# Expert weights in runs of 8 KB: a new order of rows in a mixture-of-experts stage

## The chip, the cores and the metric

The kernel runs on one core of one Trainium2 chip. The time is device microseconds from the start to the end of one execution, lower is better. Timed before the change: 954.18 us, the median of three runs (953.59 to 954.2). The profile is of one execution of the same program.

## The reference, cut to what matters

One step of a hybrid backbone for 640 tokens of 1024 features (512 latent tokens, 128 context tokens), all in 32-bit floats. A mixer (convolution and attention branches) comes first; then each token goes to two of 32 experts:

```
def block(x, cond, lw, rope, ctx_ckv, ctx_krope):
    ...
    x = x + gate1 * y
    h = rmsnorm(x, lw['norm2']) * (1 + scale2) + shift2
    x = x + gate2 * hier_moe(h, lw)
...
    a = jnp.einsum('td,edf->tef', t, lw['w_up'])
    g = jnp.einsum('td,edf->tef', t, lw['w_gate'])
    act = jax.nn.silu(g) * a * combine[:, :, None]
    out = jnp.einsum('tef,efd->td', act, lw['w_down'])
```

`w_up` and `w_gate` are 1024 x 256 for each expert, `w_down` is 256 x 1024, so an expert has three matrices of 1 MB. `combine` is zero for all but the two chosen experts of a token, so the kernel computes only those.

## The kernel before, in words

The program is written out engine by engine, with semaphores between the engines. The mixer takes the first 600 us or so. Then `add_y` (VectorE) adds the mixer's output to the tokens `x1` in ten pieces (two halves of the features, five blocks of 128 tokens), and for each block `row_gain` and `row_shift` make the normed rows: `h2_rows = x1 * gain2`, then `h2_rows * (1/rms) + shift2`. GpSimd's queue stores each block of rows to the DRAM tensor `h2_rows`. VectorE works in the order add_y(1,0), add_y(1,1), row 0, add_y(1,2), row 1, add_y(1,3), row 2, row 3, add_y(1,4), row 4; then it scales the router's logits and builds the routing: who goes where, the lists of token rows, and the order of the experts by size. The router reads `x1` and not the stored rows.

The expert stage works in tiles of 64 slots. A tile belongs to one expert; an expert with more than 64 tokens has several. Here there are 37 tiles, 35 in a fixed order (a few places in it hold two or three tiles for the largest experts) and two more in a loop. For a tile:

- GpSimd gathers 128 half rows of 512 features by a list (`gather`, L628): partitions 0 to 63 hold the first halves of 64 tokens, partitions 64 to 127 the second halves (`xg`).
- TensorE transposes it in four steps (`turn`, L802), taking every fourth column, so that partition q of step k holds feature 4q + k of a half; ScalarE copies the result to `xgT`.
- `up` (L814) multiplies it by up and gate of the expert: for each half h and step k two matmuls of 64 x 256 side by side, 32 instructions in all as the trace counts them.
- ScalarE takes the silu of the gate, VectorE the product (`act_v`, 64 x 256), TensorE turns `act_v` around in two transposes (`act_turn`, L821), VectorE copies it to `actT`.
- `down` (L833) multiplies by `w_down`; VectorE weights the result, and GpSimd's queue scatters the rows (L644).

TensorE's order in a tile is up(d), turn(d+1), down(d-1), act_turn(d).

The weights lie in six buffers for up and gate (`w_ug`, 128 partitions x 2 x 2 halves x 4 x 256) and six for down (`w_dn`, 128 x 2 x 1024). They are loaded by SP's queue alone, 96 loads of 1 MB, in the order that `sp_moe` writes out. Up and gate of experts 0 to 3 and down of 0 to 2 are issued ahead of the routing. All others wait for VectorE's expert numbers (`ranked`), and from the seventh expert on for a free buffer: `s_ug` and `s_dn` of the tile that was the last to use it. In `load_ug` a partition p gets, for each half h, the four rows 512h + 4p to 512h + 4p + 3: two runs of 4 KB in DRAM. In `load_down` it gets rows p and 128 + p: two runs of 4 KB.

Of the kernel before, what the change touches and what calls it, by code (L numbers as in the profile page):

```python
# [16 lines left out]
ALU = mybir.AluOpType  # L17
# [8 lines left out]
P = 128  # L26
# [28 lines left out]
SL = 64  # L55
# [88 lines left out]
def build(nc, io):  # L144
# [19 lines left out]
    ident = cst[:, K_ID:K_ID + P]  # L164
# [3 lines left out]
    stat = sb("stat", [P, 96])  # L168
# [85 lines left out]
    gain2 = sb("gain2", [P, 2, D], scope=p6)  # L254
    shift2 = sb("shift2", [P, 2, D], scope=p6)
# [11 lines left out]
    act_v = [sb(f"act_v{i}", [SL, DE]) for i in range(2)]  # L267
# [36 lines left out]
    x1 = sb("x1", [P, NT, D])  # L304
# [3 lines left out]
    w_dn = [sb("w_dn0", [P, 2, D])]  # L308
    sq2 = sb("sq2", [P, D])
    p7 = ExitStack()  # L310
    w_ug = [sb(f"w_ug{i}", [P, 2, 2, 4, DE], scope=p7) for i in range(2)] + ug_late[0:2]
# [11 lines left out]
    h2_rows = h2s + h2p  # L323
# [10 lines left out]
    bank = [pair[i // 2][:, i % 2 * 512:(i % 2 + 1) * 512] for i in range(8)]  # L334
# [33 lines left out]
    s_h2g = sem("h2_rows_rdy")  # L368
# [19 lines left out]
    ug_in, dn_in = ([sem(f"{n}{i}") for i in range(RING)] for n in ("up_gate_in", "down_in"))  # L388
# [40 lines left out]
    stream = [0, 0, 0, 0, 1]  # L429
# [34 lines left out]
    def nth(j0, d):  # L464

        return j0 + (d + 1)
# [6 lines left out]
    def wait_alone(eng, sem_, value):  # L473


        eng.wait_ge(sem_, value)
        if not isinstance(value, int):
            eng.sem_inc(turns[eng])
# [22 lines left out]
    def sp_moe(sp):  # L501
        def mod_row(st, part):

            return MODW[part].rearrange("(g r) c -> r g c", g=4)[st].partition_broadcast(P)

        def quarters(t):
            return t.rearrange("p (g c) -> p g c", g=4)

        def load_ug(ex, r):
            for n, w in enumerate((io["w_up"], io["w_gate"])):  # L510
                sp.dma_start(w_ug[r][:, n], w[0][bass.ds(ex, 1)].rearrange("a (h p k) c -> p (a h) k c", h=2, p=P)
                             ).then_inc(ug_in[r], 16)

        def load_down(ex, r):
            sp.dma_start(w_dn[r][:, :, :], io["w_down"][0][bass.ds(ex, 1)].rearrange("a (f p) c -> p (a f) c", p=P)
                         ).then_inc(dn_in[r], 16)

        load_ug(0, 0)

        sp.wait_ge(lo_done, N_MIX + 3)  # L520
        for st in range(2):
            sp.dma_start(quarters(gain2[:, st, :]), mod_row(st, 2)).then_inc(s_n2, 16)
        sp.dma_start(norm2_b[:, :], io["norm2"].partition_broadcast(P)).then_inc(s_n2, 16)
        for st in range(2):
            sp.dma_start(quarters(shift2[:, st, :]), mod_row(st, 1)).then_inc(s_sh2, 16)
        load_ug(1, 1)
        sp.wait_ge(piece_used, N_MIX + 3)
        for p in range(2, PRE):
            load_ug(p, p)

        sp.wait_ge(s_mixe, 2 * NT)
        load_down(0, 0)
        sp.wait_ge(s_h2g, NT)
        for st in range(2):
            for h in range(2):
                sp.dma_start(gate2[h * SL:(h + 1) * SL, st, :].rearrange("p (g c) -> p g c", g=2),
                             MODW[3].rearrange("(g r) c -> g r c", g=4)[2 * h:2 * h + 2, st].partition_broadcast(SL)
                             ).then_inc(s_g2, 16)
        sp.wait_ge(s_lg, NT)
        for p in range(1, PRE - 1):  # L540
            load_down(p, p)

        def ranked(p):
            return sp.value_load(expert_i[0:1, ORDER[p]:ORDER[p] + 1], min_val=0, max_val=NE - 1)

        sp.wait_ge(s_extra, RANKED)
        ex4 = ranked(PRE)
        load_ug(ex4, 4)
        ex5 = ranked(PRE + 1)
        load_ug(ex5, 5)  # L550
        rows_stored(sp)
        load_down(ex4, 4)
        ex6 = ranked(PRE + 2)
        sp.wait_ge(s_ug, LAST[0] + 1)
        load_ug(ex6, 0)
        sp.wait_ge(s_rdy, 3)
        load_down(3, 3)
        load_down(ex5, 5)
        sp.wait_ge(s_dn, LAST[0] + 1)
        load_down(ex6, 0)  # L560
        for p in range(RING + 1, HEAD):
            ex = ranked(p)
            sp.wait_ge(s_ug, LAST[p - RING] + 1)
            load_ug(ex, p % RING)
            sp.wait_ge(s_dn, LAST[p - RING] + 1)
            load_down(ex, p % RING)
        X = extra_of(sp)
        with sp.Fori(S + 1, X + (S + 1), 2) as j0:
            for d in range(-1, 1):
                ex = sp.value_load(expert_i[0:1, label_of(j0, d)], min_val=0, max_val=NE - 1)  # L570
                free = sp.value_load(wait_i[0:1, bass.ds(j0 + (d - S), 1)], min_val=1, max_val=S + X_MAX)
                wait_alone(sp, s_ug, free)
                load_ug(ex, slot_of(j0, d))
                wait_alone(sp, s_dn, free)
                load_down(ex, slot_of(j0, d))

        J = X + (S - 1)
        wait_alone(sp, s_ug, nth(J, 0))
        wait_alone(sp, s_dn, nth(J, 0))
        sp.dma_start(fn_b[:, :], io["final_norm"].partition_broadcast(P)).then_inc(s_fn, 16)  # L580
        for p in range(2):
            sp.wait_ge(sct[p], nth_dma(J, -p))
        for i in range(NT):
            sp.dma_start(ya[i][:, :, :], YD[2 * i * P:2 * (i + 1) * P, :].rearrange("(h p) c -> p h c", h=2)  # L584
                         ).then_inc(x_in[i], 16)
        for i in range(NT):
            store(sp, i)
        sp.wait_ge(y_out[0], 16 * 3)
        sp.wait_ge(y_out[1], 16 * 2)
        sp.wait_ge(s_latw, 32)  # L590
# [150 lines left out]
    def pe_moe(pe):  # L741
        pe.wait_ge(s_route, MASK)
        pe.wait_ge(s_tri, 3)
        for i in range(NT):
            for j in range(i):
                pe.matmul(bank[1][:, i * NE:(i + 1) * NE], one_b[:, :], mask[:, j, :], start=(j == 0), stop=False)
            x = pe.matmul(bank[1][:, i * NE:(i + 1) * NE], tri_b[:, :], mask[:, i, :], start=(i == 0), stop=True)
# [3 lines left out]
        for j in range(NT):  # L751
            x = pe.matmul(bank[2][0:NE, NE:NE + 1], mask[:, j, :], one_b[:, 0:1], start=(j == 0), stop=(j == NT - 1))
# [16 lines left out]
        for n in range(2 * NT):  # L769
            x = pe.transpose(bank[3 + n // 4][0:NE, n % 4 * P:(n % 4 + 1) * P], hot[:, n // NT, n % NT, :], ident)  # L770
# [4 lines left out]
        for n in range(2 * NT):  # L775
            x = pe.matmul(bank[6][:, 2 * n:2 * n + 2], hot_t[:, n, :], tab_b[:, :], start=True, stop=True)
# [3 lines left out]
        for a, z, col in ((NE, EXT, one_b[0:NE, 0:1]), (EXT, last, col_b[0:NE, 1:2])):  # L780
            x = pe.matmul(bank[7][0:1, a:z], col, rows_b[:, a:z], start=True, stop=True)
# [35 lines left out]

        def act_turn(j0, d):
            wait_alone(pe, s_act, nth(j0, d))
            for f in range(2):  # L820
                x = pe.transpose(bank[4][:, f * SL:(f + 1) * SL], act_v[d % 2][:, f * P:(f + 1) * P],  # L821
                                 ident[0:SL, 0:SL])
            x.then_inc(s_at, 1)

        def down(j0, d):
# [1037 lines left out]
    def _(dve):  # L1863
# [3 lines left out]
        def link(x):  # L1867

            links[0] += 1
            x.then_inc(dchain, 1)  # L1870
            dve.wait_ge(dchain, base[0] * base[1] + links[0] if base[1] else links[0])
# [55 lines left out]
        for k in range(KD):  # L1927
# [3 lines left out]
            for a, z, s in spans:  # L1931
                x = dve.tensor_scalar(xnT[:, k, a:z], xnT[:, k, a:z], gain1[:, k, s:s + 1], shsc[:, k, s:s + 1],
                                      ALU.mult, ALU.add)
# [24 lines left out]
        for i in range(NT):  # L1958
# [5 lines left out]
                                     in1=qn_b[:, :], op0=ALU.mult, op1=ALU.mult)  # L1964
            dve.scalar_tensor_tensor(out=lat[:, i, QL:QL + KVL], in0=b[:, QL:QL + KVL],
                                     scalar=stat[:, 37 + i:38 + i], in1=kvn_b[:, :], op0=ALU.mult, op1=ALU.mult)
            if i < NTS:
                x = rope(halfview(lat[:, i:i + 1, QL + KVL:LAT], 1),
                         halfview(b[:, QL + KVL:LAT].unsqueeze(1), 1), i, 1)
# [12 lines left out]
        for i in range(NT):  # L1982
# [3 lines left out]
            for c in range(2):  # L1986
                src = v3(bank[q_bank[i % 2][c]], 4, QK)
                dst = qtok[i % 2][:, 4 * c:4 * c + 4, :]
                if i < NTS:
                    dve.tensor_copy(dst[:, :, 0:NOPE], src[:, :, 0:NOPE])  # L1990
                    x = rope(halfview(dst[:, :, NOPE:QK], 4), halfview(src[:, :, NOPE:QK], 4), i, 4)
                    link(x)
                else:
                    x = link(dve.tensor_copy(dst, src))
# [137 lines left out]
        def add_y(c, i):  # L2132
# [5 lines left out]
            link(dve.tensor_mul(y, y, gate1[:, stream[i], cs]))  # L2138
            dve.tensor_add(x1[:, i, cs], x1[:, i, cs], y).then_inc(s_mixe, 1)

        def row_gain(i):
            dve.wait_ge(s_mixe, NT + i + 1)
            if i == 0:
                dve.wait_ge(s_n2, 49)
            if i == 4:
                dve.wait_ge(s_n2, 50)
                dve.wait_ge(h2_w[0], 16)
            link(dve.tensor_mul(h2_rows[i % 4][:, :], x1[:, i, :], gain2[:, stream[i], :]))

        def row_shift(i):  # L2150
            dve.wait_ge(s_rms2, i + 1)
            link(dve.reciprocal(stat[:, 64 + i:65 + i], stat[:, R2 + 8 + i:R2 + 9 + i]))
            if i == 0:
                dve.wait_ge(s_sh2, 32)
            dve.scalar_tensor_tensor(out=h2_rows[i % 4][:, :], in0=h2_rows[i % 4][:, :], scalar=stat[:, 64 + i:65 + i],
                                     in1=shift2[:, stream[i], :], op0=ALU.mult, op1=ALU.add).then_inc(s_h2g, 1)

        dve.wait_ge(s_g1, 32)
        for i in range(NT):
# [66 lines left out]
```

## Time and profile before

| | |
|---|---|
| timed, median of 3 | 954.18 us |
| profiled execution, its span | 953.3 us |
| TensorE busy | 878.3 us (92%) |
| VectorE busy | 412.8 us (43%) |
| ScalarE busy | 277.7 us (29%) |
| GpSimd busy | 111.4 us (12%) |
| DMA | 85967 packets, 198.83 MB, mean 209 GB/s |
| granted TensorE clock, mean | 0.977 of full speed |

The page gives no time of the profiled execution other than its span, from the first to the last instruction. "Busy" is an average over stages that are limited by different things: the slices of the span, 23.8 us each, tell them apart. PE is TensorE's matmuls and PEld its loads of weights; DVE is VectorE, ACT ScalarE, POOL GpSimd, SP SyncE. `L814` is line 814 of the kernel. An arrow `<-` between tensors means "is written from", an arrow in brackets means "was waited for".

### The profile page before, as it was taken

What the parts mean: (1) busy time and instruction counts of PE and PEld (TensorE: products, weight loads), DVE (VectorE), ACT (ScalarE), POOL (GpSimd) and SP (SyncE); (2) the same over time, 40 slices, a digit from 0 to 9 for tenths busy, and PEclk for the clock granted to TensorE, in tenths of its full rate; (3) what the DMA queues carried; (4) which work ended last, traced back from release to release, by engine and by line L of the source; (5) the groups of instructions that cost most, each with busy time, mean ns of one, the idle gap of its engine ahead of it and who ended that gap; (6) DMA issues with size and microseconds to landing.
All of it is one profiled execution on the core that took longest, in us unless ns stands there. A gap on an engine that the chain in (4) does not pass through costs nothing. (4 is left out here: it accounts for less than half of the span.)

```text
span 953.3 us, 14967 instructions
## 1 busy us (share of the span) xinstructions
PE 878.3 (92%) x6016; PEld 693.1 (73%) x6016; DVE 412.8 (43%) x872; ACT 277.7 (29%) x511; POOL 111.4 (12%) x123
## 2 busy tenths in 40 slices
PE   3798888999989999999999999995899999999787
PEld 3587646888789999999999998884555555555442
DVE  1358336545425235252522267538534433443333
ACT  5336835444421302212121222333111111111122
POOL 0000000000000000000000022021232333223230
PEclk9899998999999999999999999997799999999999
DMA  9944593112211222122114222879999999999958
GB/s 329 362 154 164 194 323 101 35 59 66 65 59 53 81 88 88 44 88 88 44 55 166 67 89 64 243 254 336 374 405 406 408 405 406 406 406 404 406 226 330
DMA packets 85967, 198.83 MB, mean 209 GB/s; under 512 B 11384, under 2 KB 43112, under 8 KB 85656
## 3 DMA queue, kind: packets, MB, share of 16 engines
q1 hardware_dynamic: 78088, 181.71, 52.2%
q0 software_dynamic: 7824, 16.36, 4.7%
q8 instruction: 38, 0.62, 0.3%
q14 instruction: 17, 0.14, 0.0%
HBM read 189.30 MB, written 18.17 MB: 218 GB/s over the span
## 5 line engine op out<-in xcount | busy, mean ns | idle before, releaser
L814 PE MATMUL pair<-w_ug,xgT 128*64 128x256 f32 x1184 | 137.5, 385 | 8.3 <-DMA w_ug<-in_w_gate 7.0
L1875 DVE TENSOR_TENSOR lo<-raw,hi 128x2048 fp32r<-128x2048 f32 (+3 forms) x36 | 78.5, 2182 | 114.9 <-ACT hi L1695 114.3
L1695 ACT CAST hi<-raw 128x2048 fp32r<-128x2048 f32 (+3 forms) x36 | 63.3, 1757 | 218.5 <-PE pair L1335 202.1
L814 PEld LDWEIGHTS pair<-w_ug,xgT 128*64 128x64 f32 x1184 | 83.8, 138 | 49.7 <-DMA w_ug<-in_w_gate 7.1
L1333 PE MATMUL pair<-hT,hi 128*128 128x320 f32 x512 | 116.7, 309 | 0.0
L1335 PE MATMUL pair<-hT,lo 128*128 128x320 f32 x512 | 116.7, 309 | 0.0
L1331 PE MATMUL pair<-hT,hi 128*128 128x320 f32 x512 | 116.6, 309 | 0.0
L1331 PEld LDWEIGHTS pair<-hT,hi 128*128 128x128 f32 x512 | 85.6, 188 | 0.2 <-issue 0.2
L1335 PEld LDWEIGHTS pair<-hT,lo 128*128 128x128 f32 x512 | 85.7, 188 | 0.0
L1333 PEld LDWEIGHTS pair<-hT,hi 128*128 128x128 f32 x512 | 85.5, 188 | 0.0
L833 PE MATMUL pair<-w_dn,actT 128*64 128x512 f32 x296 | 71.7, 605 | 1.3 <-issue 0.9
L957 ACT ACTIVATE sa<-pair 64x256 f32<-64x256 f32 x37 | 14.1, 380 | 201.1 <-PE pair L814 201.1
L2002 DVE TENSOR_REDUCE stat<-pair 128x1 f32<-128x640 f32 x32 | 26.4, 824 | 83.0 <-PE pair L1501 83.0
L1324 PE MATMUL pair<-hi,hT 128*128 128x512 f32 (+1 forms) x120 | 48.1, 401 | 8.8 <-DVE hT L1925 6.8
L1135 DVE TENSOR_TENSOR act_v<-pair,sa 64x256 f32<-64x256 f32 x37 | 15.4, 417 | 76.7 <-ACT sa L957 76.7
L1325 PE MATMUL pair<-lo,hT 128*128 128x512 f32 (+1 forms) x120 | 46.6, 388 | 0.0
L1316 POOL TENSOR_TENSOR hT<-merged,hT 128x640 fp32r<-128x640 f32 x5 | 11.3, 2271 | 302.0 <-ACT hT L1853 302.0
L644 POOL DMA_INDIRECT expert_rows<-yo,lists x33 | 33.3, 1008 | 113.7 <-DVE yo L1149 113.7
L1326 PE MATMUL pair<-hi,hT 128*128 128x512 f32 (+1 forms) x120 | 46.5, 387 | 0.0
L628 POOL DMA_INDIRECT xg<-h_rows,lists x37 | 37.5, 1013 | 60.1 <-PE pair L802 49.7
L1324 PE MATMUL pair<-hT,hi 128*128 128x320 f32 x128 | 42.3, 331 | 0.0
L1501 PE MATMUL pair<-kT,qT 96*128 96x320 f32 x128 | 40.2, 438 | 1.7 <-ACT prob L1781 0.9
(345 smaller groups left out, 1412.3 us busy)
## 6 DMA issues: line engine op xcount, KB each, us to landing
w_ug<-in_w_up SPq DMA_DIRECT2D x32, 1024.0 KB, 18.1
w_ug<-in_w_gate SPq DMA_DIRECT2D x32, 1024.0 KB, 20.5
w_dn<-in_w_down SPq DMA_DIRECT2D x32, 1024.0 KB, 20.2
raw<-in_w_in SPq DMA_DIRECT2D x20, 1024.0 KB, 5.3
ada_a<-in_w_ada SPq DMA_DIRECT2D x14, 1024.0 KB, 10.8
ada_b<-in_w_ada SPq DMA_DIRECT2D x8, 1024.0 KB, 11.0
ya<-expert_rows SPq DMA_DIRECT2D x5, 1024.0 KB, 9.2
raw<-in_w_conv_out SPq DMA_DIRECT2D x4, 1024.0 KB, 4.9
```

Source lines behind the costliest of these rows:

```text
L628: pool.indirect_dma_start(out=xg[p][:, :], out_offset=None, in_=h2_half, in_offset=bass.IndirectOffsetOnAxis(ap=at, axis=0), bounds_check= ...
L814: x = pe.matmul(bank[2 + d % 2][g * SL:(g + 1) * SL, 0:DE], xgT[d % 2][:, k, h * SL:(h + 1) * SL], w_ug[r][:, g, h, k, :], start=(n == 0), ...
L833: x = pe.matmul(bank[5 + d % 2][c * SL:(c + 1) * SL, :], actT[d % 2][:, f, :], w_dn[r][:, f, c * HD:(c + 1) * HD], start=(f == 0), stop=(f ...
L1324: pe.matmul(out, st[0], mv[0], start=first, stop=False)
L1325: pe.matmul(out, st[0], mv[1], start=False, stop=False)
L1326: return pe.matmul(out, st[1], mv[0], start=False, stop=last)
L1331: pe.matmul(o, st[0], m[0], start=first, stop=False)
L1333: pe.matmul(o, st[0], m[1], start=False, stop=False)
L1335: x = pe.matmul(o, st[1], m[0], start=False, stop=last)
L1501: x = pe.matmul(bank[2 * (n % 2) + c][:, 0:HALF], qh, kT[:, h, c * HALF:(c + 1) * HALF], start=True, stop=True)
L1695: act.copy(hi[n % 2][:, 0:size], raw[n % 4][:, 0:size]).then_inc(hi_done, 1)
L1875: dve.tensor_sub(lo[n % 2][:, 0:size], raw[n % 4][:, 0:size], hi[n % 2][:, 0:size].bitcast(F32)).then_inc(lo_done, 1)
```

## The change

The run of rows that a partition gets is made contiguous. For up and gate, partition p now gets rows 8p to 8p + 7 (8 KB in DRAM, in one run); the first four serve as half 0 and the last four as half 1. For down it gets rows 2p and 2p + 1 (8 KB in one run). So that features and weights still meet, `row_gain` stores the features of a row in the order (half, q, k) in place of (q, half, k), where feature = 8q + 4 half + k; `row_shift` reads `shift2` in that order too, in two instructions, one for each half; and `act_turn` takes the even columns of `act_v` in its first transpose and the odd ones in its second, in place of the first 128 and the last 128.

```diff
         def load_ug(ex, r):
             for n, w in enumerate((io["w_up"], io["w_gate"])):
-                sp.dma_start(w_ug[r][:, n], w[0][bass.ds(ex, 1)].rearrange("a (h p k) c -> p (a h) k c", h=2, p=P)
-                             ).then_inc(ug_in[r], 16)
+                sp.dma_start(w_ug[r][:, n].rearrange("p h k c -> p (h k c)"),
+                             w[0][bass.ds(ex, 1)].rearrange("a (p i) c -> p (a i c)", p=P)).then_inc(ug_in[r], 16)
 
         def load_down(ex, r):
-            sp.dma_start(w_dn[r][:, :, :], io["w_down"][0][bass.ds(ex, 1)].rearrange("a (f p) c -> p (a f) c", p=P)
-                         ).then_inc(dn_in[r], 16)
+            sp.dma_start(w_dn[r][:, :, :].rearrange("p f c -> p (f c)"),
+                         io["w_down"][0][bass.ds(ex, 1)].rearrange("a (p f) c -> p (a f c)", p=P)).then_inc(dn_in[r], 16)
...
             wait_alone(pe, s_act, nth(j0, d))
+            pairs_of = act_v[d % 2][:, :].rearrange("s (p f) -> s f p", f=2)
             for f in range(2):
-                x = pe.transpose(bank[4][:, f * SL:(f + 1) * SL], act_v[d % 2][:, f * P:(f + 1) * P],
-                                 ident[0:SL, 0:SL])
+                x = pe.transpose(bank[4][:, f * SL:(f + 1) * SL], pairs_of[:, f, :], ident[0:SL, 0:SL])
...
+        def by_fours(row):
+
+            return row.rearrange("p (q h k) -> p h q k", h=2, k=4)
+
+        def in_fours(row):
+            return row.rearrange("p (h q k) -> p h q k", h=2, k=4)
+
         def row_gain(i):
...
-            link(dve.tensor_mul(h2_rows[i % 4][:, :], x1[:, i, :], gain2[:, stream[i], :]))
+            link(dve.tensor_mul(in_fours(h2_rows[i % 4][:, :]), by_fours(x1[:, i, :]), by_fours(gain2[:, stream[i], :])))
 
         def row_shift(i):
...
-            dve.scalar_tensor_tensor(out=h2_rows[i % 4][:, :], in0=h2_rows[i % 4][:, :], scalar=stat[:, 64 + i:65 + i],
-                                     in1=shift2[:, stream[i], :], op0=ALU.mult, op1=ALU.add).then_inc(s_h2g, 1)
+            for h in range(2):
+                rows = in_fours(h2_rows[i % 4][:, :])[:, h]
+                x = dve.scalar_tensor_tensor(out=rows, in0=rows, scalar=stat[:, 64 + i:65 + i],
+                                             in1=by_fours(shift2[:, stream[i], :])[:, h], op0=ALU.mult, op1=ALU.add)
+            x.then_inc(s_h2g, 1)
```

## Rows read from the trace of the kernel before

**Rows 1.** The page, the span in 40 slices: DMA busy tenths, GB/s.

```profile
DMA  9944593112211222122114222879999999999958
GB/s 329 362 154 164 194 323 101 35 59 66 65 59 53 81 88 88 44 88 88 44 55 166 67 89 64 243 254 336 374 405 406 408 405 406 406 406 404 406 226 330
```

**Rows 2.** Windows; after each engine's busy us: TensorE's clock, DMA share, GB/s.

```profile
500.60:505.80 5.20, 5.20 (x37) 5.20 (x36) 2.29 (x1) 0.30 (x1) 0.00 (x0) 1.00 1.01 427
700.00:860.00 160.00, 160.00 (x1152) 86.42 (x1150) 63.91 (x127) 23.64 (x50) 50.23 (x50) 1.00 1.03 406
860.00:900.00 40.00, 34.27 (x240) 17.73 (x236) 13.91 (x29) 5.31 (x11) 11.10 (x11) 1.00 1.03 406
```

**Rows 3.** TensorE in order of time: start us, us, instruction [idle before, releaser].

```profile
855.51 3.67 PE L814 MATMUL pair<-w_ug,xgT 128*64 128x256 f32 x32
...
861.92 3.67 PE L814 MATMUL pair<-w_ug,xgT 128*64 128x256 f32 x32
...
875.98 3.67 PE L814 MATMUL pair<-w_ug,xgT 128*64 128x256 f32 x32 [1.16 <-DMA w_ug<-in_w_gate]
...
917.35 3.67 PE L814 MATMUL pair<-w_ug,xgT 128*64 128x256 f32 x32 [0.49 <-DMA w_ug<-in_w_gate]
```

**Rows 4.** Waits from 860 to 925 us: us in total, times, longest.

```profile
PE pair L814 <- DMA w_ug<-in_w_gate: 7.0, 5, 2.0
```

**Rows 5.** DMA: packets by size, and issues with KB each and us to landing.

```profile
DMA packets 85967, 198.83 MB, mean 209 GB/s; under 512 B 11384, under 2 KB 43112, under 8 KB 85656
...
w_ug<-in_w_up SPq DMA_DIRECT2D x32, 1024.0 KB, 18.1
...
sgm<-gate_rows SPq DMA_DIRECT2D x2, 1280.0 KB, 6.9
```

**Rows 6.** SP's queue in order of time: first load after the routing, and last.

```profile
669.86 0.39 SPq L511 DMA_DIRECT2D w_ug<-in_w_up  x1
...
900.13 1.98 SPq L515 DMA_DIRECT2D w_dn<-in_w_down  x1
```

**Rows 7.** VectorE in order of time around the normed rows.

```profile
640.15 1.28 DVE L2155 SCALAR_TENSOR_TENSOR h2s<-h2s,stat,shift 128x1024 f32<-128x1024 f32 x1
641.35 0.69 DVE L2138 TENSOR_TENSOR pair<-pair,gate 128x512 f32<-128x512 f32 x1
...
651.98 0.69 DVE L2138 TENSOR_TENSOR pair<-pair,gate 128x512 f32<-128x512 f32 x1
...
657.01 0.31 DVE L2196 TENSOR_TENSOR lg<-lg,shift_bc 128x144 f32<-128x144 f32 x1 [0.45 <-ACT lg L916]
```

**Rows 8.** VectorE's groups by line and shape: busy us, mean ns | idle before.

```profile
L1143 DVE SCALAR_TENSOR_TENSOR yg<-gate,weights,yg 128x512 f32<-128x512 f32 x37 | 27.8, 751 | 1.9 <-DVE yg L1140 0.7
L2155 DVE SCALAR_TENSOR_TENSOR h2s<-h2s,stat,shift 128x1024 f32<-128x1024 f32 x3 | 3.9, 1285 | 0.1
L1097 DVE TENSOR_TENSOR tile_hot<-r,cst 128x580 bf16<-128x580 f32 x1 | 0.8, 755 | 0.0
L1025 DVE TENSOR_TENSOR first_val<-hot,cst 128x80 bf16<-128x80 f32 x1 | 0.2, 235 | 0.0
```

**Rows 9.** TensorE's weight loads by line: ns min/median/max, first and last start.

```profile
L802 PEld LDWEIGHTS pair<-cst,xg x152: 195/209/226, 672.7 to 921.3; 128*128 128x128 f32 x152
L690 PEld LDWEIGHTS pair<-cst,x x40: 138/140/143, 619.4 to 653.7; 128*128 128x128 f32 x40
L821 PEld LDWEIGHTS pair<-cst,act_v x74: 134/136/140, 681.0 to 922.1; 64*128 64x128 f32 x74
```

**Rows 10.** GpSimd in order of time: the first gather.

```profile
668.47 1.09 POOL L628 DMA_INDIRECT xg<-h_rows,lists  x1 [10.09 <-DVE lists L1044]
```

**Rows 11.** The gathers of L628: us from issue to landing.

```profile
DMA to landing us min/median/max: 4.2/6.3/7.7
```

## The prediction

> **What bounds the kernel now.** I read the page's 40 slices first, then the windows of the expert stage, then who waited for whom there, then TensorE's instructions in order of time around each wait. In the slices, the reader is to see one plateau: from about 690 to 905 us the core moves 404 to 408 GB/s in every slice, with the DMA engines at nine tenths or more [rows 1]. That is the expert stage, in which 96 MB of weights are read. The windows say that this plateau has two halves. From 700 to 860 us the stream is at 406 GB/s and TensorE has no gap at all (160.00 of 160.00 us); from 860 to 900 us the stream is at the same 406 GB/s and TensorE is busy for only 34.27 of 40 us [rows 2]. So the stream is always full, and TensorE is full until it has eaten what the six buffers hold ahead. The order of time shows it by tile: up/gate matmuls start at 855.51 and 861.92, a pace of 6.41 us, and the first one that waits for weights starts at 875.98, after 1.16 us [rows 3]. Five tiles wait so, the last at 917.35, and the sum is 7.0 us [rows 3, 4]. That sum is all that a faster stream can give back here: below it TensorE's own 6.41 us a tile sets the end.
>
> **The change part by part.** The profile's own time is its span, 953.3 us; the median of the timed runs is 954.18, 0.9 above, which I carry over unchanged.
>
> *Packets.* Each of the 96 loads keeps its 1 MB and its place in the queue; it has 128 runs of 8 KB instead of 256 of 4 KB. What a longer run is worth is read from a load already in the trace: the two loads of `sgm`, 1280 KB each, have 10 KB runs, are issued from the same queue, and move 427 GB/s in a window that they nearly fill, at the same engine share (1.01) as the expert stage's 1.03 [rows 2, 5]. That long runs are not cut into pieces is seen in the packet counts: 311 packets are of 8 KB or more, and these two loads alone make 256 [rows 5]. An engine's time for a packet is 16 x 4096 / 406 = 161.4 ns and 16 x 10240 / 427 = 383.7 ns, so a byte costs 36.2 ps and a packet 13 ns more; 8 KB comes to 309.6 ns, or 423 GB/s. A load falls from 2.583 to 2.477 us of the stream, by 0.106 us. The bounds are nothing (the 427 came from the quiet around `sgm`, without gathers) and 427 GB/s itself (0.128 us a load). I take 0.106.
>
> Eleven loads are issued ahead of the routing; the other 85 begin at 669.86, when the expert numbers are known, and the last is issued at 900.13 [rows 6]. The last up/gate pair is complete with the 84th, so it lands 84 x 0.106 = 8.9 us sooner. At the first of the five waits 69 loads are in: 7.3 us sooner, where 1.16 is missing. So all five waits go, 7.0 us in all, and the stream has 1.9 us in hand at the last. It keeps that as long as a load gains 7.0 / 84 = 0.083 us or more. What is late next is TensorE's pace. The buffers do not stop the stream earlier: an `up` load takes 18.1 us in the median from issue to landing [rows 5], over two experts deep, so a 4% faster stream does not run dry.
>
> *The sum of rows and gain* (`row_gain`). Same 1024 elements; the output is contiguous, the two inputs are read in runs of four floats out of eight. The nearest row is the product that reads runs of four out of 32 (L1025): 80 elements in 235 ns, and 580 elements in 755 ns elsewhere (L1097) [rows 8]. That is 1.04 ns an element between them, the same as in `row_shift` of before (1285 against 751 ns for 512 more, 1.04). Runs of four cost nothing there; I take 0, with half rate as the other bound (1.07 us a row).
>
> *Two halves for the shift* (`row_shift`). 1024 elements in 1285 ns become twice 512; the nearest row, of the same operation with 512, has 751 [rows 8]. By durations that is 1502 - 1285 = 0.22 us more a row. By starts it is less: the old instruction is followed after 1.20 us [rows 7], so 0.08 of it overlaps, and the two halves take 2 x 0.67 = 1.34, 0.14 more. Is it hidden? VectorE works without a gap from before 640.15 on, and four of the five rows lie ahead of the last `add_y` at 651.98, after which come the last squares, the logits and the whole routing [rows 7]. So four rows count: 0.56 to 0.88 us, and I take 0.7. The fifth is covered by the 0.45 us in which VectorE waits for ScalarE's scaled logits [rows 7]; without that cover it would be 0.2. The delay passes on in full: the lists go out later, hence the first gather (it waited 10.09 us for them [rows 10]), hence the first tile, and with it TensorE's whole row of tiles; the 85 loads start later by the same 0.7, so the stream keeps its 1.9 us in hand.
>
> *Rows of `act_v` by pairs* (`act_turn`). TensorE loads 64 x 128 weights with a step of two floats, twice a tile, 74 times. Contiguous loads take 140 ns (L690) and these now 136; a load with a step of four floats, the gathered rows of L802, takes 209 [rows 9]. So the bounds are 0 and 74 x 69 ns = 5.1 us on TensorE, which is the engine that sets the pace once the weights come in time. Nothing hides it: the two transposes stand between two groups of matmuls. The step of two is nearer to one than to four, and I take 0.
>
> The Trainium skill speaks to that pair of rows in "SBUF — State Buffer", section "Door 1: The DMA port swizzle": memory lines are of 16 bytes, and two hits in a line are wanted for full speed. By it a step of two floats, two to a line, is free, and a step of four, one to a line, is not, though the same place calls strides up to four floats free; the trace's 209 against 140 ns speaks against that last half sentence.
>
> *Queues.* SP issues the same DMAs in the same order; POOL's gathers and scatters share the engines with packets twice as long. A gather of 128 rows lands 6.3 us after its issue in the median, 7.7 at most [rows 11]; it has two tiles, 12.8 us, less 2 for TensorE's transposes and POOL's own work. Eight rows an engine, each behind a packet that is 148 ns longer, add 1.2 us. Hidden.
>
> *Sum.* 953.3 - 7.0 + 0.7 = 947.0 in the profile, 947.9 as a timed run.
>
> **The rivals.**
>
> *The step of two costs like the step of four.* For it: no load with a step of two is in the trace. Against: nearness. Price up to 5.1 us, and half of it, 2.6, if a longer load lies half under the transpose before it. 947.9 + 2.6 to 5.1 = 950.5 to 953.0. Chance 0.14.
>
> *Longer packets gain little.* If the 427 GB/s were due to the quiet around `sgm`, a load might gain a quarter of the 0.106 us: 84 x 0.027 = 2.3 us, and the stream keeps setting the end: 954.18 - 2.3 + 0.7 = 952.6. Against it: the share of the engines is the same in both windows, so it is the packet that got cheaper by the byte, not the engine that got busier [rows 2]. Chance 0.08. The Trainium skill has a rule of that size: "DMA: Bandwidth & Descriptors", section "Why small descriptors are slow (HBM only)", puts the fixed cost at about three cycles a packet of 32-byte beats. By it 4 KB would be 131 cycles and 8 KB 259, 1.1% less, an estimate of 2.5 us over the 84 loads; the trace's 13 ns on 161 is over three times as much.
>
> *The packets are not longer after all*, cut at 4 KB on the way: then only the 0.7 us of VectorE remains, 954.9. The packet counts speak against it. Chance 0.04.
>
> *Slower: VectorE at half rate for runs of four out of eight.* Place: rows 0 to 4 ahead of the routing. Price 1.07 us for the product and 1.07 for the two halves, 2.1 a row, 4 x 2.1 + 1.8 for the fifth (2.1 + 0.2 - 0.45) + 0.7 = 10.9 in place of 0.7: 954.18 - 7.0 + 10.9 = 958.1. It decides from 7.0 us on, 1.4 a row. Against it stands L1025's 235 ns. Chance 0.04.
>
> *Slower: gathers starve behind the longer packets.* From a landing of some 11 us on, each further microsecond is paid by over 30 tiles. The nearest row has 7.7 at most. Chance 0.02.
>
> **How the numbers follow.** The forecast has 0.68, with 946.8 (VectorE's halves covered, and 0.4 us around the five waits gone as well) to 949.0 (0.9 of VectorE and a fifth of the step's bound) as its own range. The range reaches up over the first rival's larger part and the second's: 946.8 to 952.6, which leaves out 0.15 to 0.2. A measurement of this kernel tells 0.2%, 1.9 us, from no change, so faster ends at 952.3 and slower begins at 956.1. Faster: 0.68 + 0.11 of the first rival + 0.04 of the second (where a load gains a little over that quarter) = 0.83. Slower: 0.05 of the last two. The rest, 0.12, is no change.
>
> **What would show each step.** Right: a plateau near 420 GB/s in place of 406; no wait of L814 for `w_ug` at the last tiles, and tiles 6.41 us apart to the end; `row_shift` as ten instructions near 751 ns and the first tile 0.7 us later; loads of L821 still near 136 ns. The forecast is wrong if L821's loads go towards 209 and the pace with them, if the plateau stays below 419 GB/s (0.083 us a load) with waits left at the end, or if `row_gain` leaves 1.22 us.

## The result, and the profile after

The changed kernel takes 951.12 us (median of 12 runs, 948.66 to 953.89), the kernel before in the same rounds 954.24 us (12 runs, 952.1 to 955.96). The ratio is 0.9967, with a 95% interval of 0.9952 to 0.9982: 3.1 us faster, 1.7 to 4.6. Forecast were 947.9 us, a gain of 6.3, with 946.8 to 952.6 as the range. The sign is right and the time lies in the range, but half of the gain is missing, and it is the first rival's interval (950.5 to 953.0) that holds it.

| | before | after |
|---|---|---|
| profiled span | 953.3 us | 949.8 us |
| stream, 700 to 860 us | 406 GB/s | 415 GB/s |
| TensorE's wait for weights (L814) | 7.0 us | none |
| tile to tile, TensorE | 6.41 us | 6.53 us |
| load of 64 x 128 weights in `act_turn`, median | 136 ns | 204 ns |

The page of the changed kernel in 40 slices, with DMA busy tenths and GB/s, answers [rows 1]. The plateau has moved from 404 to 408 up to 413 to 416:

```profile
DMA  9944593022211222222114122778999999999958
GB/s 333 349 165 153 195 338 102 25 69 66 66 59 45 89 88 67 65 88 86 46 44 177 46 99 68 236 220 345 374 416 414 416 415 414 415 414 416 413 203 331
```

The windows of the changed kernel (busy us of PE, PEld, DVE, ACT and POOL, then clock, DMA share, GB/s) answer [rows 2]. From 860 to 900 us TensorE is busy for all of 40.00 us, where it was for 34.27. The last line is the window around `sgm`, whose loads the change does not touch. They are issued 0.19 us later in this execution (498.43 in place of 498.24), so the window is moved by as much:

```profile
700.00:860.00 160.00, 160.00 (x1130) 87.38 (x1128) 62.63 (x125) 23.21 (x48) 49.49 (x49) 1.00 1.02 415
860.00:900.00 40.00, 40.00 (x288) 21.92 (x286) 16.07 (x32) 5.80 (x12) 12.11 (x12) 1.00 1.02 415
...
500.79:505.99 5.20, 5.20 (x37) 5.20 (x36) 2.29 (x1) 0.31 (x1) 0.00 (x0) 1.00 1.00 423
```

The long runs are not cut on the way: 73679 - 61080 = 12599 packets are of 8 KB or more, where 311 were, and the 12288 new ones are 96 loads of 128. The packets by size answer [rows 5]:

```profile
DMA packets 73679, 198.83 MB, mean 209 GB/s; under 512 B 11384, under 2 KB 43112, under 8 KB 61080
```

TensorE of the changed kernel in order of time (start us, us, instruction) answers [rows 3]. No up/gate matmul waits for weights any more. But 871.67 to 878.20 is 6.53 us, and the two transposes between the tiles last 0.45 us, where they took 0.33:

```profile
871.67 3.67 PE L814 MATMUL pair<-w_ug,xgT 128*64 128x256 f32 x32
877.82 0.45 PE L822 MATMUL pair<-cst,act_v 64*128 64x64 f32 x2
878.20 3.67 PE L814 MATMUL pair<-w_ug,xgT 128*64 128x256 f32 x32
...
913.88 3.65 PE L814 MATMUL pair<-w_ug,xgT 128*64 128x256 f32 x32
```

The weight loads of that line, as ns min/median/max, answer [rows 9]:

```profile
L822 PEld LDWEIGHTS pair<-cst,act_v x74: 192/204/216, 681.0 to 918.7; 64*128 64x128 f32 x74
```

The step of two floats costs 204 ns a load, next to the 209 of the step of four and far from the 136 of contiguous columns. The span adds up: from the first tile's start to the last tile's start the kernel before takes 917.35 - 674.62 = 242.73 us and the changed one 913.88 - 674.63 = 239.25, 3.48 less, the whole 3.5 of the span. The distances from tile to tile say what it is made of: five of them lose 7.3 us of waiting (the 7.0 of [rows 4] and what lies around the waits), and the tiles up to the last two grow by 0.11 us each, 3.8 us together.

VectorE's groups by line and shape (busy us, mean ns, idle) answer [rows 8], and two rows in order of time answer [rows 7]:

```profile
L2164 DVE SCALAR_TENSOR_TENSOR h2s<-h2s,stat,shift 128x512 f32<-128x512 f32 x6 | 4.2, 749 | 0.1
L2155 DVE TENSOR_TENSOR h2s<-x,gain 128x1024 f32<-128x1024 f32 x3 | 3.7, 1220 | 0.0
```

```profile
652.67 0.69 DVE L2138 TENSOR_TENSOR pair<-pair,gate 128x512 f32<-128x512 f32 x1
...
657.71 0.31 DVE L2206 TENSOR_TENSOR lg<-lg,shift_bc 128x144 f32<-128x144 f32 x1 [0.32 <-ACT lg L916]
```

The two halves are there, 749 ns each. From the second of the last five pieces of `add_y` (637.36 before, 637.54 after) to the fifth it is 15.13 us in place of 14.62: 0.51 for four rows, 0.13 a row. `row_gain` has stayed at 1220 ns.

### The profile page after: what moved, and what is told of

The parts are those of the page before. It is cut to its first block and busy times, and to the rows that moved or that the text cites. A ratio compares the mean times of both kernels' runs of the same rounds, so it can differ in the third digit from the quotient of the medians.

```text
span 949.8 us, 14972 instructions
## 1 busy us (share of the span) xinstructions
PE 882.6 (93%) x6016; PEld 698.1 (73%) x6016; DVE 413.6 (44%) x877; ACT 277.7 (29%) x511; POOL 111.5 (12%) x123
## 2 busy tenths in 40 slices
DMA packets 73679, 198.83 MB, mean 209 GB/s; under 512 B 11384, under 2 KB 43112, under 8 KB 61080
## 5 line engine op out<-in xcount | busy, mean ns | idle before, releaser
L814 PE MATMUL pair<-w_ug,xgT 128*64 128x256 f32 x1184 | 137.5, 385 | 1.2 <-ACT xgT L951 1.2
L814 PEld LDWEIGHTS pair<-w_ug,xgT 128*64 128x64 f32 x1184 | 84.3, 138 | 41.6 <-issue 3.8
L1324 PE MATMUL pair<-hi,hT 128*128 128x512 f32 (+1 forms) x120 | 49.1, 409 | 8.8 <-DVE hT L1925 6.8
L1326 PE MATMUL pair<-hi,hT 128*128 128x512 f32 (+1 forms) x120 | 47.5, 396 | 0.0
L628 POOL DMA_INDIRECT xg<-h_rows,lists x37 | 37.5, 1013 | 54.6 <-PE pair L802 44.3
L1153 DVE COPY actT<-pair 128x128 f32<-128x128 f32 x37 | 10.8, 291 | 72.8 <-PE pair L822 72.8
```

Source lines behind the costliest of these rows:

```text
L628: pool.indirect_dma_start(out=xg[p][:, :], out_offset=None, in_=h2_half, in_offset=bass.IndirectOffsetOnAxis(ap=at, axis=0), bounds_check= ...
L814: x = pe.matmul(bank[2 + d % 2][g * SL:(g + 1) * SL, 0:DE], xgT[d % 2][:, k, h * SL:(h + 1) * SL], w_ug[r][:, g, h, k, :], start=(n == 0), ...
L1324: pe.matmul(out, st[0], mv[0], start=first, stop=False)
L1326: return pe.matmul(out, st[1], mv[0], start=False, stop=last)
```

## The experiments

Theory A, formed from the trace after: the missing gain went into TensorE's weight loads with a step of two. Theory B, its rival: longer packets disturb TensorE's reads and make every tile slower. They part in the first two runs. The first four runs and the later ones were timed in two sets, each against the kernel before on the same chip.

**The step moved to VectorE.** The changed kernel, with VectorE's product putting the even columns of `act_v` first; TensorE reads contiguous halves.

```diff
-            pairs_of = act_v[d % 2][:, :].rearrange("s (p f) -> s f p", f=2)
             for f in range(2):
-                x = pe.transpose(bank[4][:, f * SL:(f + 1) * SL], pairs_of[:, f, :], ident[0:SL, 0:SL])
+                x = pe.transpose(bank[4][:, f * SL:(f + 1) * SL], act_v[d % 2][:, f * P:(f + 1) * P],
+                                 ident[0:SL, 0:SL])
...
+            def pairs(ap):
+                return ap.rearrange("s (p f) -> s p f", f=2)
-            dve.tensor_mul(act_v[d % 2][:, :], bank[2 + d % 2][0:SL, 0:DE], sa[d % 2][:, :]).then_inc(s_act, 1)
+            dve.tensor_mul(act_v[d % 2][:, :].rearrange("s (f p) -> s p f", f=2), pairs(bank[2 + d % 2][0:SL, 0:DE]),
+                           pairs(sa[d % 2][:, :])).then_inc(s_act, 1)
```

> The changed kernel, but VectorE's product writes act_v with even columns first and odd columns behind, and TensorE takes contiguous halves of it again. Theory A (the step of two in TensorE's weight loads cost 0.11 us a tile, 3.9 us in all): the loads of act_turn fall from 204 to about 136 ns, the tiles from 6.53 to 6.41 us apart; the last up/gate pair still lands near 911.9 us, so TensorE waits again, some 2 us at the last tiles, and the time is about 949.2 us (2 us under the changed kernel, 5 under the one before). Theory B (the tile is slower because longer packets disturb TensorE's reads): tiles stay 6.53 apart and the time stays near 951.1.

Measured: 948.76 us, ratio 0.9945 (0.9926 to 0.9963). TensorE's loads and its tiles in this run:

```profile
L821 PEld LDWEIGHTS pair<-cst,act_v x74: 134/138/142, 681.1 to 917.9; 64*128 64x128 f32 x74
```

```profile
874.93 3.67 PE L814 MATMUL pair<-w_ug,xgT 128*64 128x256 f32 x32
...
881.35 3.67 PE L814 MATMUL pair<-w_ug,xgT 128*64 128x256 f32 x32
...
896.48 3.67 PE L814 MATMUL pair<-w_ug,xgT 128*64 128x256 f32 x32 [2.03 <-DMA w_ug<-in_w_gate]
...
912.90 3.67 PE L814 MATMUL pair<-w_ug,xgT 128*64 128x256 f32 x32 [0.17 <-DMA w_ug<-in_w_gate]
```

From 874.93 to 881.35 it is 6.42 us again, with 8 KB packets at the full 415 GB/s, so theory B falls. And TensorE waits for weights again, 2.2 us in all: the stream is not as far ahead as the prediction had it. In the changed kernel these waits are gone because the weights come sooner and because TensorE comes later.

**The step alone.** The kernel before, with `act_turn` by pairs and nothing else.

```diff
+            pairs_of = act_v[d % 2][:, :].rearrange("s (p f) -> s f p", f=2)
             for f in range(2):
-                x = pe.transpose(bank[4][:, f * SL:(f + 1) * SL], act_v[d % 2][:, f * P:(f + 1) * P],
-                                 ident[0:SL, 0:SL])
+                x = pe.transpose(bank[4][:, f * SL:(f + 1) * SL], pairs_of[:, f, :], ident[0:SL, 0:SL])
```

> The kernel before with the step of two in act_turn alone (weights and rows keep their old order, so the experts' sums take the wrong columns; nothing of the amount of work changes). Theory A: tiles 6.53 us apart with 4 KB packets, loads of act_turn near 204 ns; the stream still sets the end, so the waits for weights shrink from 7.0 to about 3.4 us and the time stays at 954.2, plus 0.1 to 0.3. Theory B: tiles 6.41 apart as before, waits 7.0 us, time 954.2.

Measured: 954.75 us, ratio 1.0017 (1.0001 to 1.0034). The loads and two neighbouring tiles of this run, with 4 KB packets:

```profile
L822 PEld LDWEIGHTS pair<-cst,act_v x74: 191/202/216, 680.0 to 921.3; 64*128 64x128 f32 x74
```

```profile
870.66 3.67 PE L814 MATMUL pair<-w_ug,xgT 128*64 128x256 f32 x32
...
877.19 3.67 PE L814 MATMUL pair<-w_ug,xgT 128*64 128x256 f32 x32
```

The tiles are 6.53 us apart with the weights in 4 KB packets, and the waits for weights shrink to this (us in total, times, longest), where [rows 4] had 7.0:

```profile
PE pair L814 <- DMA w_ug<-in_w_gate: 3.2, 3, 2.2
```

Theory A is shown from both sides: the step of two makes the tile longer with packets of either size, and without it the tile is short with either. In this kernel, where TensorE waits for the stream at the end, the step takes its time out of the waits: from the second tile's start to the last one's it is 235.58 us, where the kernel before needs 235.55. The ratio stands for 1.6 us, above the expected 0.1 to 0.3; its interval, 0.1 to 3.2 us, holds them.

**One part alone: up and gate.** Up and gate in 8 KB with the stored rows in the matching order; down and `act_turn` as before. The edit is against the changed kernel.

```diff
         def load_down(ex, r):
-            sp.dma_start(w_dn[r][:, :, :].rearrange("p f c -> p (f c)"),
-                         io["w_down"][0][bass.ds(ex, 1)].rearrange("a (p f) c -> p (a f c)", p=P)).then_inc(dn_in[r], 16)
+            sp.dma_start(w_dn[r][:, :, :], io["w_down"][0][bass.ds(ex, 1)].rearrange("a (f p) c -> p (a f) c", p=P)
+                         ).then_inc(dn_in[r], 16)
...
-            pairs_of = act_v[d % 2][:, :].rearrange("s (p f) -> s f p", f=2)
...
-                x = pe.transpose(bank[4][:, f * SL:(f + 1) * SL], pairs_of[:, f, :], ident[0:SL, 0:SL])
+                x = pe.transpose(bank[4][:, f * SL:(f + 1) * SL], act_v[d % 2][:, f * P:(f + 1) * P],
+                                 ident[0:SL, 0:SL])
```

> Up and gate in runs of 8 KB with the rows in the matching order; down in runs of 4 KB and act_turn on contiguous halves, as before. 56 of the 84 loads that count are longer. If a long load gains what the changed kernel's stream showed (0.06 to 0.07 us): the last pair lands 3.4 to 3.9 us sooner, TensorE at 6.41 us a tile waits for it about 3 us in all, time about 950.6. If a load gains the 0.106 us of the prediction: 5.9 us sooner, time about 948.3.

Measured: 951.0 us, ratio 0.9975 (0.9961 to 0.9988), near the smaller gain of the two expected; the stream runs at 412 GB/s and TensorE waits 4.1 us in three tiles.

**One part alone: down.** Down in 8 KB with `act_turn` by pairs; up, gate and the stored rows as before. The edit is against the kernel before.

```diff
         def load_down(ex, r):
-            sp.dma_start(w_dn[r][:, :, :], io["w_down"][0][bass.ds(ex, 1)].rearrange("a (f p) c -> p (a f) c", p=P)
-                         ).then_inc(dn_in[r], 16)
+            sp.dma_start(w_dn[r][:, :, :].rearrange("p f c -> p (f c)"),
+                         io["w_down"][0][bass.ds(ex, 1)].rearrange("a (p f) c -> p (a f c)", p=P)).then_inc(dn_in[r], 16)
...
+            pairs_of = act_v[d % 2][:, :].rearrange("s (p f) -> s f p", f=2)
...
+                x = pe.transpose(bank[4][:, f * SL:(f + 1) * SL], pairs_of[:, f, :], ident[0:SL, 0:SL])
```

> Down alone in runs of 8 KB with act_turn by pairs; up and gate and the rows as before, VectorE's two halves left out. 28 of the 84 loads are longer: at 0.06 to 0.07 us each the last pair lands 1.7 to 2.0 us sooner; tiles are 6.53 apart, and the stream still sets the end: about 952.3, with some 1 to 2 us of waits for weights. On VectorE's halves: if the first tile starts when the lists are ready, it starts about 0.5 us sooner than in the changed kernel (674.1); if it starts when the first gather has landed behind the loads, as the row of before suggests (0.61 us of wait), it starts at 674.6 again.

Measured: 952.56 us, ratio 0.9991 (0.9979 to 1.0003), which by itself is not told from no change; 409 GB/s, waits of 1.1 us. The streams of the four kernels step evenly with the share of long loads: 406, 409 (one in three), 412 (two in three), 415 (all). On VectorE's halves: the first gather was issued at 666.91 and the first tile began at 673.24, 6.3 us later, with 0.79 us of waiting for that gather. That is neither of the two expected times, because the whole front of the stage lay 1.6 us earlier in this execution. What can be read is the distance from the first gather's issue to the first tile. Over the ten profiled executions, those of the runs below among them, it is 5.46 to 5.55 us where TensorE does not wait for that gather (six of them, 4 KB and 8 KB), and 5.9 to 6.3 where it does, by 0.35 to 0.79 (four, 4 KB and 8 KB).

**The product reads by pairs.** As the first experiment, with the same elements in the other order: VectorE reads with a step of two and writes contiguous. The edit is against the first experiment.

```diff
             def pairs(ap):
-                return ap.rearrange("s (p f) -> s p f", f=2)
+                return ap.rearrange("s (p f) -> s f p", f=2)
...
-            dve.tensor_mul(act_v[d % 2][:, :].rearrange("s (f p) -> s p f", f=2), pairs(bank[2 + d % 2][0:SL, 0:DE]),
+            dve.tensor_mul(act_v[d % 2][:, :].rearrange("s (f p) -> s f p", f=2), pairs(bank[2 + d % 2][0:SL, 0:DE]),
                            pairs(sa[d % 2][:, :])).then_inc(s_act, 1)
```

> As the run in which VectorE's product puts the even columns of act_v first, but in the other order of the same elements: it reads the two inputs with a step of two and writes contiguous. If the 610 ns of the product in that run (417 before) came from writing with a step of 128 floats, the product returns to about 417 ns; if any uneven step costs, it stays at 500 to 610. TensorE's loads stay near 136 ns and the tiles 6.41 us apart; only in the last two tiles does TensorE wait for the product, so the time is 948.4 to 948.8, no more than 0.4 us under that run.

Measured: 950.12 us, ratio 0.9957 (0.9935 to 0.9979), above the expected time. The product is back at its old duration; the first line is the run that writes with a step, the second this one:

```profile
L1138 DVE TENSOR_TENSOR act_v<-pair,sa 64x256 f32<-64x256 f32 x37 | 22.6, 610 | 71.7 <-ACT sa L957 71.7
```

```profile
L1138 DVE TENSOR_TENSOR act_v<-pair,sa 64x256 f32<-64x256 f32 x37 | 15.4, 417 | 71.2 <-ACT sa L957 71.2
```

So it is the write with a step of 128 floats that cost VectorE 193 ns, and reading with a step of two, from PSUM and SBUF alike, costs it nothing.

**The changed kernel once more**, beside that run.

> The changed kernel once more, beside the run above on the same chip: 951.1 us, 2 to 2.5 us slower than with the even columns put first by VectorE.

Measured: 951.62 us, ratio 0.9968 (0.9953 to 0.9983). Timed beside it in the same set, the kernel whose product reads by pairs is 1.5 us faster; the first experiment's ratio, from the other set, says some 2 us. But the intervals overlap (0.9926 to 0.9963 and 0.9935 to 0.9979 against 0.9953 to 0.9983), so by times alone the gain is not shown. The profiles say more, by the time from the first and from the second tile's start to the last tile's:

| kernel | first to last tile, us | second to last tile, us | stream, GB/s | TensorE's waits for weights, us |
|---|---|---|---|---|
| before | 242.73 | 235.55 | 406 | 7.0 |
| step alone, 4 KB | 243.11 | 235.58 | 406 | 3.2 |
| down 8 KB | 240.41 | 233.37 | 409 | 1.1 |
| up and gate 8 KB | 239.90 | 232.68 | 412 | 4.1 |
| changed | 239.25 | 232.03 | 415 | 0 |
| changed, once more | 239.26 | 232.02 | 415 | 0 |
| 8 KB, step in VectorE's write | 237.96 | 230.93 | 415 | 2.2 |
| 8 KB, step in VectorE's read | 237.48 | 229.04 | 415 | 0.7 |

The second column is there because the first tile differs from one execution to the next. It begins at a granted clock of 0.50, the 1.2 GHz level, after TensorE has been idle for most of the routing (busy for 0.94 of the 5 us from 660 to 665 us in the kernel before), and reaches 1.00, the 2.4 GHz level, within the tile. Its up/gate matmuls take 5.07 us in the run with the step in the write and 6.49 in the run with the step in the read, where those of a later tile take 3.67. So in the latter run the second tile starts 1.3 us later after the first load (12.95 us in place of 11.67), and waits that are 1.5 us shorter follow in the main from that; the order of the product's elements is not shown to be the reason.

Taking TensorE's step out of the changed kernel thus gives 1.3 to 1.8 us from the first tile (1.1 to 3.0 from the second), and not 3.8, as waits for weights come back.

**What a long packet is worth.** Open was why the stream has 415 GB/s and not the 423 predicted. Theory C: the gathers' 4 KB packets are in the mix. Theory D: a packet of the weights itself gains less. Two runs, of one execution each, take the gathers' bytes away, one from the kernel before and one from the changed one, by the same edit. Almost no token row is then fetched, so the experts' results mean nothing, and 5.2 MB in some 1290 packets leave the trace:

```diff
-                bounds_check=2 * T - 1, oob_is_err=False).then_inc(gat[p], 16)
+                bounds_check=0, oob_is_err=False).then_inc(gat[p], 16)
```

> The kernel before with gathers that fetch almost no row (the bound on the row number is 0, so all other rows are left out and the tiles are zeros); scatters and loads as they were. The stream then consists of 4 KB packets of weights and the scatters: 404 to 408 GB/s as before if a packet of the gathers costs what one of the loads does. The stage is then bound by TensorE alone, at 6.41 us a tile.

> The changed kernel with gathers that fetch almost no row, as in the run beside it. Theory C (the 415 GB/s of the changed kernel falls short of the predicted 423 because 4 KB packets of the gathers are in the mix): 418 to 423 GB/s here while the stream is full, 12 to 17 above the run with 4 KB. Theory D (an 8 KB packet of weights itself gains less than the quiet window of sgm suggested): 414 to 417, no more than 10 above the run with 4 KB.

Measured, by the same window of both (4 KB first, then 8 KB):

```profile
700.00:860.00 160.00, 160.00 (x1154) 86.63 (x1154) 63.93 (x127) 24.15 (x50) 50.16 (x50) 1.00 1.03 405
```

```profile
700.00:860.00 160.00, 160.00 (x1136) 87.93 (x1136) 63.52 (x126) 23.18 (x48) 48.47 (x48) 1.00 1.02 415
```

405 and 415: with the gathers it was 406 and 415, and theory C falls; the scatters were still in the mix. The run with 4 KB has one more answer: without the gathers' bytes its weights come in time, no tile waits for them, and the tiles take 235.52 us from first to last, 7.2 less than before. That is close to the 7.0 us that the prediction set as the limit of any gain from the stream, seen by another way. The run with 8 KB, which has TensorE's step of two and does not wait either, takes 239.24: where nothing else sets the pace the step costs 3.7 us.

## Why the prediction was wrong, step by step

*What bounds the kernel:* right. The stream was full before and is full after, the waits that went were worth 7.3 us, and in the changed kernel TensorE's pace sets the end. But that all five waits went was partly luck: the stream alone would have left some, as the packets below show.

*`act_turn` by pairs: the step that failed.* The prediction bounded it by 0 and 5.1 us and took 0, "nearer to one than to four". The loads went to 204 ns, the price of the step of four, and the tiles from 6.41 to 6.53 us. Of the 68 ns more a load, 56 reach the pace: measured are 0.11 us a tile and 3.8 us in all, three fifths of the forecast gain. The first rival, at a chance of 0.14, is what happened. The prediction itself said that nothing hides the step; the nearness was no argument. A cost that jumps between one row and the next is not found by the distance to either, and with both ends open and the engine on the path, the middle, 2.6 us, would have given 950.5.

The Trainium skill, "SBUF — State Buffer", section "Door 1: The DMA port swizzle", says that two hits in a 16-byte line suffice; by it the step of two would have been free. In these runs it is not, and the measurement decides: 204 and 202 ns in two kernels against 136 to 138.

*Packets:* right in kind, but a load gains a little over half of what was taken, so this term was mis-sized too. By the windows it is 1.0486 MB / 406 - 1.0486 MB / 415 = 0.056 us, not 0.106. The first experiment says the same by its last tile, which waited for weights: 912.90, after a first load at 670.30, is 242.60 us, where the kernel before needs 917.35 - 669.86 = 247.49, so 4.9 us over 84 loads or 0.058 a load. (The run with the step in the read gives 5.5 us, 0.065.) The prediction's own threshold was 0.083, so the stream was never to be 1.9 us in hand, and waits would have stayed even with the first step at 0. In the changed kernel this miss did not show, as TensorE had become slower by more. The two runs without TensorE's step show it: 948.76 and 950.12 us, not 947.9. So the second rival, longer packets that gain little, came true in part.

The source of the price was short: one window of 5.2 us in one execution. The same stretch after the issue of the same loads reads 423 GB/s in the changed kernel, and 412 to 429 over the ten profiled executions. By the prediction's own working these would have given 0.031 to 0.115 us a load, and their median, 423, 0.087, next to the threshold. Why the weights gain still less, 0.056 to 0.065, stays open.

The Trainium skill's rule of three cycles a packet ("DMA: Bandwidth & Descriptors", section "Why small descriptors are slow (HBM only)") gives, as an estimate, 1.1%. Measured are 2.2 to 2.5%, about halfway between that and the 4% taken.

*`row_gain` and `row_shift`:* right. The runs of four cost nothing (1220 ns), the halves 0.13 us a row, 0.51 ahead of the last `add_y` where 0.56 to 0.88 stood. The fifth row is covered, and VectorE still waits 0.32 us there. That the first tile comes 0.7 us later was not borne out in the pair of profiles (674.62 and 674.63), though the first gather's issue is 0.70 later (668.47 and 669.17; 0.18 of it is there already at the second `add_y`): in the execution before, TensorE then waited 0.61 us for that gather's rows, and in the other it did not. The prediction named the chain and missed that this wait, which comes in some executions only, lay in it.

*Queues:* right. The gathers land after 7.0 us in the median and 8.3 at most, 0.7 and 0.6 more than in [rows 11], and no tile waits for one:

```profile
DMA to landing us min/median/max: 3.2/7.0/8.3
```

## What to carry to other kernels

When a new order of data saves time on one engine, count every engine that now reads or writes it with a step, and price that step where the engine has slack: here the same pairs cost TensorE 0.11 us a tile, 3.8 us on the path, and add nothing to VectorE's product when VectorE reads them. An operation that no row shows, on the engine that sets the pace, is worth the middle of its bounds, not the kinder end. And a rate for 200 us of transfers should not be taken from one window of 5 us, which read 412 to 429 GB/s from one execution to the next. Two such errors can hide each other: here the step hid that the stream was not far enough ahead.

## What the runs showed of the hardware

TensorE's loads of 32-bit weights take 136 ns contiguous and 204 with a step of two (64 x 128), and 140 contiguous and 209 with a step of four (128 x 128): one jump, not a slope. VectorE's product of 64 x 256 takes 417 ns with inputs read by a step of two as with contiguous ones, and 610 with its output written by a step of 128 floats. A load of 1 MB from one queue, with the stream full, takes 2.58 us of it in runs of 4 KB and 2.53 in runs of 8 KB (1.0486 MB at 406 and at 415 GB/s).
